# A hybrid encoder layer: routing and experts in one block, the first gather alone on the queues, filter weights padded to 128 rows, one weight split moved

## What was changed

The routing and the expert stage become functions that return their five engine programs, and one block runs both after each other; the barrier and the clearing of semaphores between them are gone. Chunk 6 is no longer loaded at the routing stage's end but by the expert part, which first waits for the gather to land. VectorE's first two low halves of expert weights wait until GpSimd has issued the gather (a small memset marks it). The low filter weights have 128 rows, the upper 64 set to zero once by GpSimd, and are multiplied with the whole stacked features. ScalarE's split of the first two up-projection weight tiles comes behind the `yhi` step of the turn before the last, no longer behind the `zhi` step of the last. Re-indented lines are not shown.

```diff
-    wtaps_lo = sb("wout_lo", [FILT_HIDDEN, CT, 4 * P], F32R)
+    wtaps_lo = sb("wout_lo", [P, CT, 4 * P], F32R)
...
             nc.gpsimd.dma_start(ahead_rest[1][:, :], io["ahead1_rest"]).then_inc(ahead_in[1], 16)
+            nc.gpsimd.memset(wtaps_lo[FILT_HIDDEN:P, :, :].bitcast(F32), 0.0).then_inc(w_pad, 1)
...
+                    pe.wait_ge(w_pad, 1)
...
                         nc.tensor.matmul(out, feat[:, t0:t0 + m], whi, start=True, stop=False)
-                        last = nc.tensor.matmul(out, feat[0:FILT_HIDDEN, t0:t0 + m], wlo, start=False, stop=True)
+                        last = nc.tensor.matmul(out, feat[:, t0:t0 + m], wlo, start=False, stop=True)
...
-                if st == ("zhi", len(TURNS) - 1):
+                if st == ("yhi", len(TURNS) - 2):
                     act.wait_ge(kmm, before[len(TURNS)])
                     for i in range(2):
                         act.wait_ge(g.up_w_in[i], 32 if i % 2 == 0 else 16)
                         act.activation(g.wu_hi[i][:, :, :], g.up_w[i][:, :, :], ACT.Copy).then_inc(g.wu_hi_done, 1)
...
             for n in range(3, RING):
                 load_chunk(sp, g, n)
-            for n in range(RING, AHEAD):
-                sp.wait_ge(g.ew_lo_done, 2 * (n - RING + 1))
-                load_chunk(sp, g, n)
...
+        dve.wait_ge(issued, 1)
         for u in range(2):
             dve.wait_ge(g.ew_hi_done, u + 1)
             nc.vector.tensor_tensor(g.ew_lo[u][:, :], g.ring[u // 2][:, u % 2 * HC:(u % 2 + 1) * HC], g.ew_hi[u][:, :].bitcast(F32),
                                     ALU.subtract).then_inc(g.ew_lo_done, 1)
...
             nc.gpsimd.indirect_dma_start(g.xe[0:SLOTS, :], None, g.hnS[:, :], bass.IndirectOffsetOnAxis(ap=g.slot_tok[0:SLOTS, 0:1], axis=0))\
               .then_inc(g.gath, 16)
+        nc.gpsimd.memset(g.issue_mark[0:1, :], 0.0).then_inc(issued, 1)
...
-AHEAD = RING + 1
+AHEAD = RING
...
-    with nc.Block() as block:
-        @block.sync
-        def _(sp):
+    def sync(sp):
+        sp.wait_ge(gath, 16)
         for n in range(AHEAD, E * CHUNKS):
...
-        stage_route(g)
-        g.sem.end_stage()
+        route = stage_route(g)
         sb.at = top
-        stage_experts(g)
+        experts = stage_experts(g)
+        with nc.Block() as block:
+            @block.sync
+            def _(sp):
+                route[0](sp)
+                experts[0](sp)
...
```

More of the change, by code:

```diff
@@ new lines, in scalar, with weights, rows, out_weights @@
+    def scalar(act):
+        def weights(i):
+            act.wait_ge(g.up_w_in[i % 4], (32 if i % 2 == 0 else 16) * (i // 4 + 1))
+            if i >= 2:
+                act.wait_ge(upd, 4 * (i - 1))
+            act.activation(whi[i % 2][:, :, :], g.up_w[i % 4][:, :, :], ACT.Copy).then_inc(wh, 1)
+        def rows(k):
+            for c in row_parts(k):
+                act.activation(uhi[:, k, c], up(k)[:, c], ACT.Copy).then_inc(u_hi, 1)
+        def out_weights(k):
+            act.wait_ge(g.w_out_in[k], 16)
+            act.activation(ohi[:, k, :], raw[:, k, :], ACT.Copy).then_inc(o_hi, 1)
+        act.wait_ge(g.up_attn_in, 16 * GROUP)
+        for k in range(GROUP):
+            rows(k)
+        act.wait_ge(up_in, 16 * (KT - GROUP))
+        for k in range(GROUP, KT):
+            rows(k)
+        for m in range(KT):
+            i = m + 2
+            if m % 2 == 0 and i < NW:
+                weights(i)
+            for b in range(2):
+                if m % 2 == 1 and b == 1 and i < NW:
+                    weights(i)
+                act.wait_ge(summed, 2 * m + b + 1)
+                act.activation(mhi[:, m, b * HALF:(b + 1) * HALF], banks[(2 * m + b) % 4][1][:, 0:HALF], ACT.Copy).then_inc(m_hi, 1)
+                if 2 <= m < 6:
+                    out_weights(2 * (m - 2) + b)
+        for i, (t0, m) in enumerate(TOK_TILES):
+            if i >= 2:
+                act.wait_ge(st[i % 2], 16 * (i // 2))
+            for b in range(2):
+                act.wait_ge(h2d, 2 * i + b + 1)
+                act.activation(hn[i % 2][0:m, b * BANK:(b + 1) * BANK], h[i % 2][0:m, b * BANK:(b + 1) * BANK], ACT.Square,
+                               accum_out=ss[0:m, b, i:i + 1]).then_inc(sq, 1)
+            act.wait_ge(mean, i + 1)
+            act.activation(rs[0:m, i:i + 1], ss[0:m, 2, i:i + 1], ACT.Sqrt).then_inc(root, 1)
+            act.wait_ge(trn, i + 1)
+            if i:
+                act.wait_ge(lmm, i)
+            act.activation(hT[:, 0:4, 0:m], g.ps[4][:, :].rearrange("p (k t) -> p k t", k=4)[:, :, 0:m], ACT.Copy).then_inc(t_act, 1)
+        act.wait_ge(own, NTOK + 4)
+        act.activation(lg[:, :, :], lg[:, :, :], ACT.Exp).then_inc(exd, 1)
+        act.wait_ge(aft, 1)
+        act.activation(af[0][ROWS[1], 0:PART], g.ps[7][ROWS[1], PART:2 * PART], ACT.Copy).then_inc(af_act, 1)
+        act.activation(af[0][ROWS[1], PART:WIDE], g.ps[6][ROWS[1], 0:WIDE - PART], ACT.Copy).then_inc(af_act, 1)
+        for u in range(4):
+            act.wait_ge(g.ring_in[u // 2], 16)
+            act.activation(g.ew_hi[u][:, :], g.ring[u // 2][:, u % 2 * HC:(u % 2 + 1) * HC], ACT.Copy).then_inc(g.ew_hi_done, 1)
@@ new lines, in tensor, with product, turn, logits @@
+    def tensor(pe):
+        def product(i, b):
+            t0, m = TOK_TILES[i]
+            if i < 2 and b == 0:
+                pe.wait_ge(m_lo, 2 * KT - 3 + i)
+            if i >= 2:
+                pe.wait_ge(h2d, 2 * (i - 2) + b + 1)
+            for k in range(KT):
+                if i == 0 and b == 0:
+                    pe.wait_ge(o_lo, k + 1)
+                    pe.wait_ge(m_lo, 2 * k + 1)
+                if i == 3 and b == 0 and k == 0:
+                    pe.wait_ge(m_lo, 2 * KT)
+                last = three_passes(nc, acc[i % 2][b][0:m, :], mhi[:, k, t0:t0 + m], mlo[:, k, t0:t0 + m],
+                                    ohi[:, k, b * BANK:(b + 1) * BANK], olo[:, k, b * BANK:(b + 1) * BANK], k == 0, k == KT - 1)
+            last.then_inc(prod, 1)
+        def turn(i):
+            t0, m = TOK_TILES[i]
+            if i:
+                pe.wait_ge(t_act, i)
+                pe.wait_ge(t_dve, i)
+            else:
+                pe.wait_ge(m_lo, 2 * KT - 1)
+            for k in range(KT):
+                if k % 4 == 0:
+                    pe.wait_ge(h2d, 2 * i + k // 4 + 1)
+                last = nc.tensor.transpose(g.ps[4 + k // 4][:, (k % 4) * P:(k % 4) * P + m], h[i % 2][0:m, k * P:(k + 1) * P],
+                                           ident[0:m, 0:m])
+            last.then_inc(trn, 1)
+        def logits(i):
+            t0, m = TOK_TILES[i]
+            pe.wait_ge(t_act, i + 1)
+            pe.wait_ge(t_dve, i + 1)
+            if i:
+                pe.wait_ge(lgd, i)
+            else:
+                pe.wait_ge(gained, 1)
+                pe.wait_ge(m_lo, 2 * KT)
+            for k in range(KT):
+                last = nc.tensor.matmul(g.ps[6][0:m, 0:E], hT[:, k, 0:m], wrg[:, k, :], start=(k == 0), stop=(k == KT - 1))
+            last.then_inc(lmm, 1)
+        for i in range(NW):
+            c, q = divmod(i, 2)
+            pe.wait_ge(wh, i + 1)
+            pe.wait_ge(wl, i + 1)
+            order = [(k, u) for k in range(GROUP) for u in range(4)] if c == 0 else [(k, u) for u in range(4) for k in range(GROUP)]
+            for k, u in order:
+                m, b = divmod(u, 2)
+                if c and k == 0:
+                    pe.wait_ge(m_lo if q else gd, 4 * (c - 1) + u + 1)
+                if c == 0:
+                    n = GROUP * q + k
+                    pe.wait_ge(u_lo, n + 2 if n or b else 1)
+                last = three_passes(nc, banks[u][q][:, 0:HALF], whi[q][:, k, m * P:(m + 1) * P], wlo[i % 4][:, k, m * P:(m + 1) * P],
+                                    uhi[:, GROUP * q + k, b * HALF:(b + 1) * HALF], ulo[:, GROUP * q + k, b * HALF:(b + 1) * HALF],
+                                    k == 0, k == GROUP - 1)
+                if k == GROUP - 1:
+                    last.then_inc(upd, 1)
+        product(0, 0)
+        product(0, 1)
+        for i in range(1, NTOK):
+            product(i, 0)
+            turn(i - 1)
+            product(i, 1)
+            logits(i - 1)
+        turn(NTOK - 1)
+        logits(NTOK - 1)
+        pe.wait_ge(afd, 1)
+        pe.wait_ge(lgd, NTOK)
+        for i, (t0, m) in enumerate(TOK_TILES):
+            last = nc.tensor.transpose(g.ps[7 - i // 4][0:EE, (i % 4) * P:(i % 4) * P + m], parts[0:m, i, :], ident[0:m, 0:m])
+        last.then_inc(aft, 1)
+        pe.wait_ge(bd, 6)
+        for q in range(2):
+            last = nc.tensor.transpose(g.ps[4][0:SLOTS, q * P:q * P + EE], both[:, q, :], ident[0:EE, 0:EE])
+        last.then_inc(btd, 1)
@@ new lines, in tensor, with turn, body @@
+    def tensor(pe):
+        def turn(kind, c, n):
+            for k in range(4):
+                src = hid[0:SLOTS, k * P:(k + 1) * P] if kind == "h" else xe[0:SLOTS, (4 * c + k) * P:(4 * c + k + 1) * P]
```

(239 more changed lines are left out.)

797 lines of the change are left out of this document (223 added, 574 removed).

## What the kernel has to compute

```python
n = _rmsnorm(h, norm_mix_g[i]); proj = n @ w_in[i]
a_out = _window_attention(q, k, v, attn_sink[i])
kf = _hyena_filter_spectra(L, ...)          # a (L x 64) @ wout (64 x FILT_OUT), times a decay, then an FFT
h_out = _hyena(hy, hy_conv_w[i], hy_conv_b[i], kf, hy_skip[i])
merged = sigmoid(g_a) * (a_out @ w_attn_up[i]) + sigmoid(g_h) * (h_out @ w_hyena_up[i])
h = h + merged @ w_out[i]
# expert choice, 16 experts, cap = 2 * n / 16
aff = softmax(t @ w_router); g, idx = top_k(aff.T, cap); xe = t[idx]
hid = silu(xe @ w_gate) * (xe @ w_up)       # 1024 -> 2048
ye = (hid @ w_down) * g                     # 2048 -> 1024
out = zeros_like(t).at[idx].add(ye)
return _rmsnorm(h + out, norm_final_g)
```

## Where the time went without the edit

| What | Value |
| --- | --- |
| Time, median of 3 runs | 1986.47 us (1981.39 to 1986.96) |
| Profiled execution, own time / span | 1984.68 us / 1982.9 us |
| Busy: PE / DVE / ACT / POOL | 94% / 71% / 61% / 16% |
| Hyena, 480 to 640 us: PE busy in four windows of 40 us | 37.96, 37.36, 37.98, 38.16 us, granted clock 1.00 |
| the same: DVE busy | 29.09, 25.52, 28.34, 24.74 us |
| 440 to 480 us: PE busy, clock, DMA share | 35.78 us, 0.82, 1.00 |
| 640 to 680 us: PE busy, DMA share | 30.03 us of 40, 0.79 |
| 800 to 850 us (routing): PE busy | 27.11 us of 50 |
| 1100 to 1980 us (experts): PE busy, DMA share | 865.18 us of 880, 1.01, 369 GB/s |
| Matmul of high filter weights (128 rows, L1202) | 72 times, median 286 ns |
| Matmul of low filter weights (64 rows, L1203) | 72 times, median 380 ns |
| Indirect gather issued in the expert loop (L2044) | 15 times, 1016 to 3059 ns, median 1384 ns |

### Profiler output for the unedited kernel

One profiled execution on the slowest core, in us unless ns is written; L12 is line 12 of the kernel. 1 busy time (PEld: TensorE's weight loads), 2 busy tenths in 40 slices (PEclk: granted clock), 3 DMA queues, 4 the chain that ended last, 5 costly groups with the idle time before them and its releaser, 6 DMA issues.

```text
span 1982.9 us, 25130 instructions
## 1 busy us (share of the span) xinstructions
PE 1855.6 (94%) x9286; PEld 1445.9 (73%) x9286; DVE 1409.5 (71%) x1447; ACT 1202.1 (61%) x1340; POOL 318.1 (16%) x220
## 2 busy tenths in 40 slices
PE   5999999969998899659999999999999999999996
PEld 5989777847888898447777777777777777777774
DVE  5664211127666442469999999999999999999997
ACT  4225665634444331337777777777777777777776
POOL 1224111125552340010000000001001100010010
PEclk8999999969999999879999999999999999999998
DMA  6332121146011746469999999999999999999995
GB/s 191 106 85 82 54 87 66 40 123 169 27 51 48 261 145 220 151 208 370 365 377 382 380 376 374 392 379 369 379 383 379 373 385 377 374 375 389 379 353 191
DMA packets 240392, 506.51 MB, mean 255 GB/s; under 512 B 22081, under 2 KB 56745, under 8 KB 240264
## 3 DMA queue, kind: packets, MB, share of 16 engines
q1 hardware_dynamic: 229640, 484.64, 67.7%
q0 software_dynamic: 10688, 21.03, 4.4%
HBM read 474.64 MB, written 31.41 MB: 255 GB/s over the span
## 4 chain that ended last, share of the span: by engine, by line
PE 54%; DVE 1%; issue 0%; ACT 0%; POOL 0%; POOLq 0%; DVEq 0%; ACTq 0%
PE bank L245 18%; PE bank L244 17%; PE bank L246 17%; PE bank L2074 2%; DVE we_lo L2207 1%; DVE w_ring L2272 0%; ACT we_hi L2132 0%; POOL out L2065 0%; DVE w_ring L2288 0%; ACT L2148 0%; DVE expert_out L2272 0%; DVE w_ring L2293 0%; ACT w_ring L2192 0%; DVE gate_silu L2225 0%; ACT gate_sigmoid L2148 0%
## 5 line engine op out<-in xcount | busy, mean ns | idle before, releaser
L2207 DVE TENSOR_TENSOR we_lo<-w_ring,we_hi 128x2048 fp32r<-128x2048 f32 x382 | 864.9, 2288 | 73.5 <-ACT we_hi L2132 68.8
L2132 ACT ACTIVATE we_hi<-w_ring 128x2048 fp32r<-128x2048 f32 x380 | 724.6, 1915 | 98.0 <-PE bank L246 97.9
L244 PE MATMUL bank<-we_hi,gathered_turned_hi 128*100 128x512 f32 x1024 | 405.4, 396 | 1.4 <-DVE gathered_turned_lo L2211 1.4
L245 PE MATMUL bank<-we_lo,gathered_turned_hi 128*100 128x512 f32 x1024 | 404.2, 395 | 0.0
L246 PE MATMUL bank<-we_hi,gathered_turned_lo 128*100 128x512 f32 x1024 | 402.2, 393 | 0.0
L246 PEld LDWEIGHTS bank<-we_hi,gathered_turned_lo 128*100 128x100 f32 x1024 | 168.7, 165 | 67.8
L244 PEld LDWEIGHTS bank<-we_hi,gathered_turned_hi 128*100 128x100 f32 x1024 | 168.8, 165 | 67.6 <-issue 1.7
L245 PEld LDWEIGHTS bank<-we_lo,gathered_turned_hi 128*100 128x100 f32 x1024 | 168.6, 165 | 64.5
L244 PE MATMUL bank<-normed_hi,w_hi 128*128 128x400 f32 x544 | 199.4, 366 | 11.4 <-ACT gate_sig L635 6.9
L244 PE MATMUL bank<-we_hi,hidden_turned_hi 128*100 128x512 f32 x512 | 204.0, 398 | 0.0
L245 PE MATMUL bank<-we_lo,hidden_turned_hi 128*100 128x512 f32 x512 | 201.3, 393 | 0.0
(11 more groups left out here) (310 smaller groups left out, 2581.5 us busy)
## 6 DMA issues: line engine op xcount, KB each, us to landing
w_ring<-in_w_exp_gate SPq DMA_DIRECT2D x64, 2048.0 KB, 15.3
w_ring<-in_w_exp_up SPq DMA_DIRECT2D x64, 2048.0 KB, 14.7
w_ring<-in_w_exp_down SPq DMA_DIRECT2D x64, 2048.0 KB, 16.3
w_raw<-in_w_in SPq DMA_DIRECT2D x68, 256.0 KB, 4.1
gate_rows<-gate_sig SPq DMA_DIRECT2D x16, 400.0 KB, 2.5
sig_pair<-gate_rows SPq DMA_DIRECT2D x8, 800.0 KB, 5.9
hy_conv_rows<-u_conv SPq DMA_DIRECT2D x12, 400.5 KB, 3.3
w_out<-in_w_out SPq DMA_DIRECT2D x8, 512.0 KB, 8.7
```

Of the source, the lines that this page charges most:

```text
L244: nc.tensor.matmul(out, whi, xhi, start=first, stop=False)
L245: nc.tensor.matmul(out, whi, xlo, start=False, stop=False)
L2132: act.activation(whi[(2 * k + half) % 4][:, :], ring[k % RING][:, half * HC:(half + 1) * HC], ACT.Copy).then_inc(w_hi, 1)
L2207: nc.vector.tensor_tensor(wlo[u][:, :], ring[k % RING][:, half * HC:(half + 1) * HC], whi[u][:, :].bitcast(F32), ALU.subtract).then_inc(w_ ...
```

## On the chip

The edit saved 1.4% of the run time.

The changed kernel takes 1957.33 us in the median of four runs (1954.03 to 1959.66), the kernel before 1984.03 us (1981.39 to 1986.96) beside them: ratio 0.9864, 95% interval 0.984 to 0.9887, which is 22 to 32 us less. The profiled executions differ by 29.1 us of span (1982.9 and 1953.8). Where these 29.1 us lie is read from five points of both timelines; the first and the last matmul are those of the high filter weights.

A forecast was written before the change was run, and what follows sets the result against it. TensorE was taken to bound the Hyena stage and experts, a VectorE, GpSimd and DMA chain the end of routing between. Terms of 15, 3.5 and 9.5 us sum to 28 us: 1986.5 becomes 1958.5 us, range 1950 to 1970.

The forecast's parts named there:

- Padding: Hyena filter matmuls: 128 rows everywhere cut wide pairs from 0.62 to 0.24 us; 18 plus 4.5 us saved, 15 us counted.
- The step that a part would not land: Hyena stage: a third of pairs runs before 480 us with DMA full; faster PE waits more for VectorE's taps; 15 us counted.
- Moved split: End of Hyena stage: ScalarE stood 3.63 us before the weights' DMA with a finished bank waiting behind; 3.5 us land.
- Boundary: Routing to experts: gather issued undisturbed (1.0 us) and alone, rows near 853.5, first product 9.5 us earlier.
- The experts keep the earlier start: Expert stage: ring slack, as ScalarE waits for PE and not for chunks, so the boundary's 9.5 us is kept.
- the fear that the weight DMA, at a share of 1.01, would take it back: Experts: part of the strongest opposing case, weight DMA cancels the earlier start; ends near 1991 us; slower given 0.02.
- The half-clock start: Start of PE at half clock, claimed to stay; no separate size given.
- The memset: GpSimd's memset fits into its wait for the filter weights or costs a microsecond; opposing case: delays the stage by 3 us.

The follow-up runs named there:

- the two holds: Kernel before plus only VectorE waiting until the gather is issued and chunk 6 until it has landed, two blocks and barrier kept; 1976.92 us, ratio 0.9957.

## Afterwards

### Why the prediction was right, and where it was not exact

The prediction was 1958.5 us, 28 us less than 1986.5; measured were 1957.33 us and a ratio of 0.9864, 27 us less. The main cause is that the low filter weights, multiplied with 64 rows between 128-row matmuls, made TensorE pay at every change of the row count: with the padding to 128 rows alone the kernel took 1971.66 us beside 1985.54, 13.9 us less (10 to 20 by its interval), half of the whole. The second is the first gather's late landing: from the slot tokens to the first expert product it took 17.86 us before and 8.71 after.

- **Padding: 15 us counted of 22.5 us of TensorE time; the stretch of the filter matmuls gave 14.2 us, of which 11 to 12 us are the padding's.** With 128 rows a pair costs 0.24 us, as foreseen (starts 0.12 us apart). The 0.62 us before were too many: the rows read for it show a pair of 0.21 + 0.31 = 0.52 us, as 29 of the 48 wide pairs have that open a group, and only the 19 behind another 64-row matmul cost 0.63 us. With 24 narrow pairs at 0.19 us that is some 20 us of TensorE time at the full clock, and not 22.5 (an estimate from these distances). The step that a part would not land held: TensorE's waits for VectorE's taps within that stretch grew from 12.8 to 21.4 us, and 20 less 8.6 is 11.4. The rest of the 14.2 us goes, as far as the runs show, with the clock: the same unpadded code took 180.9 us in the kernel before and 178.4 us in the one that only has the two holds, where TensorE had the full clock earlier and kept it; all five padded kernels took 166.6 to 167.3 us. That 15 us and 14.2 us lie so close is in part luck. That it was the change of rows, and not the 64-row matmul by itself, was an assumption when it was made; with the 64-row matmuls merely sorted (high, high, low, low) the kernel took 5.8 us less, and one of them followed another after 0.12 us. The Trainium skill states the rule in "TensorEngine Tiling (Array Packing)", Key Properties: "Mode switching requires drain", for a change between tiling modes, of which 64 rows is one. By that rule, the trace agrees: 0.21 to 0.32 us at the changes, 0.12 us between equals, and none at the 73-row matmuls, whose successor of 128 rows started 0.12 us later.
- **Moved split: 3.5 us predicted; 3.5 us.** The stretch from the last filter matmul to the last gate product fell from 34.0 to 30.5 us. With the padding but without the moved split it was 34.7 us. The step is right and its size in part luck: the 3.5 us were taken from ScalarE's wait of 3.63 us for the weights' DMA, but the bank said to be waiting behind it was finished at 638.3 us, 2.6 us into that wait. What held the copy of this bank until 642.29 us was the last 1.1 us of the wait and, for 2.9 us, the two splits with the second wait of 0.88 us, 4.0 us in all, of which 3.5 us landed.
- **Boundary: 9.5 us predicted; 9.15 us.** The prediction named three causes (the stretched issue, the chunk beside the gather, the barrier) and did not size them apart. The runs do: an issue without VectorE's split beside it is worth 3.99 us (gap 12.70 to 8.71), keeping chunk 6 off the queues 4.03 us (16.73 to 12.70), the single block 1.13 us (17.86 to 16.73). Taken in this order they sum to 9.15, and the order matters: with VectorE held, taking out the wait of chunk 6 changed nothing (gap 8.72 us). The single block, which is most of the diff's lines, is thus the smallest part, as long as the gather is late; behind a quick gather it is worth 2.16 us.
- **On the stretched issue.** GpSimd's issue took 5.04 or 5.05 us wherever VectorE's split of 4.49 us ran beside it, and 1.09 us in every run where VectorE was held, while VectorE's split lasted 4.49 us either way. In the kernel before it ended 0.96 us after VectorE's two operations, which is about its own undisturbed length. The Trainium skill states a rule for this in "SBUF — State Buffer", section "SBUF: two separate sides": VectorE and GpSimd share a port pair under an exclusive lock, which a VectorE operation with two SBUF inputs, as this split is, takes against a GpSimd operation that reads SBUF, as the gather reads its slot tokens, and the one that comes second waits for the whole instruction of the first. By that rule, the trace agrees in that the later one loses 4 us and the earlier nothing. The trace does not show that the lock is the cause, nor why GpSimd was held through both of VectorE's operations and not only the first.
- **The experts keep the earlier start.** From their first product to the end it took 1116.8 us before and 1116.4 after; the fear that the weight DMA, at a share of 1.01, would take it back did not come true. The half-clock start also stayed as foreseen: the granted clock was 0.50 from 837.4 to 841.0 us, and the first product was followed after 0.54 us (837.41 to 837.95), where 0.23 us is usual later.
- **The memset** took 1.80 us and cost nothing: GpSimd's wait for the filter weights shrank from 2.77 to 0.99 us, and its first sum began 4.97 us after their load's issue, against 4.91.
- **Not foreseen:** a start of the Hyena stage that is 1.7 us earlier in this pair of profiles. The load of the filter weights was issued 1.74 us earlier already, ahead of any change in the code, and the difference lies within the 5.6 us over which that start wanders between profiles, so it belongs to no term.

### What to carry to other kernels

A 64-row matmul among 128-row ones is read by its distance to its neighbours, not by its duration. Padded with zeros it followed its neighbour after 0.12 us, as between equals, and both changes of the row count were gone; where padding is impossible, sort equals together. What is won on TensorE is not what the kernel wins: look at whom it waits for next. When an indirect DMA from GpSimd is on the critical path, look at what VectorE does in the microseconds of its issue and at which bulk load is about to start; one hold on VectorE can move both. A barrier behind a slow transfer is nearly free until the transfer is made fast.

### What the runs showed of the hardware that was not expected

**The end of a block and the gather.** In the kernel before, every engine had finished its work in the routing block by 853.8 us, and the rows landed at 862.2 us (13.4 us after the issue at 848.75). VectorE's first operation of the next block needs nothing of the gather and still began only here:

```profile
863.22 0.06 DVE L2303 MEMSET start_credits<- 1x1 f32 x1 [10.38 <-PEq L227]
```

With the two holds the rows landed at 851.7 us and the next block began at 853.9 us, 1.7 us after chunk 6 had been issued (852.25) and long before it can have landed, which took 8 us or more in these runs; so it is not that chunk that a block's end waits for. That it is the gather follows from these times alone; no run takes the gather out.

**The clock.** Between 455 and 460 us the kernel before ran at a mean granted clock of 0.69, and the same code, in the run with the two holds alone, at 1.00. Windows of both kernels, the kernel before first (columns: window, its length, then busy us and instructions of PE, PEld, DVE, ACT and POOL, granted clock, DMA share, GB/s):

```profile
450.00:455.00 5.00, 4.39 (x19) 2.58 (x17) 1.64 (x4) 3.25 (x8) 2.35 (x5) 0.84 1.25 335
455.00:460.00 5.00, 5.00 (x29) 4.97 (x29) 4.38 (x7) 1.99 (x4) 5.00 (x7) 0.69 1.70 345
```

```profile
450.00:455.00 5.00, 4.38 (x23) 2.91 (x24) 2.67 (x6) 4.08 (x10) 2.71 (x5) 1.00 1.31 331
455.00:460.00 5.00, 4.68 (x36) 4.15 (x36) 4.82 (x7) 2.25 (x6) 5.00 (x6) 1.00 1.85 357
```

Read by the microsecond, the clock of the kernel before was 1.00 from 452 to 454 us, fell to half (0.50) from 455 to 458 and was 1.00 again from 459; in the other run it was 1.00 from 450 on. TensorE was busy for 0.39 us of the microsecond from 454 in the one and for 0.38 us of that from 453 in the other. The stretch of the filter matmuls, whose code is the same in both, took 180.9 and 178.4 us. So some 2 us of the 14.2 us that this pair of profiles gives to the padding may be the clock's and not the padding's; against 178.4 us the padded kernels' 166.6 to 167.3 us are 11.1 to 11.8 us shorter. The timed ratio, 0.9925 with its interval from 0.9901 to 0.9949, holds both. Why the clock was granted differently in these windows stays open.
